# First mixer with its tiles taken in the order sample, first, second, and the last tile's output projection taken by halves

## What was changed

The two passes over the tiles go in the order sample, first, second; the lists of projections that lie beside the tiles keep their places by position. In the second pass the sample's output projection is done within the first prompt tile, in one piece in the second of the two places; the first prompt tile's is done within the second prompt tile, in two parts as before. The second prompt tile's output projection follows the pass, in two halves of 512 columns. Transposes and router products of the sample and the first prompt tile lie between and behind the halves, those of the second prompt tile come last. ScalarE, VectorE and GpSimd take the tiles in the same new order. Cut to its core:

```diff
+ORDER = (2, 0, 1)
...
+            def output_half(t, p):
+
+                w = W[:, p, :].rearrange("p (k n) -> p k n", k=KT)
+                bank = L0.open(pe)
+                for k in range(KT):
+                    last = mm(bank[:, :], zT[:, k, COL[t]:COL[t] + P], w[:, k, :], k == 0, k == KT - 1)
+                L0.close(last)
+                piece_done.append((L0.full.sem, L0.full.made))
...
                 E["z_ready"].wait(pe)
-                for t in range(TILES):
+                for i, t in enumerate(ORDER):
                     n, c = N_TOK[t], COL[t]
                     to_tokens(t, (4, 5, 6))
-                    if t:
-                        for k in range(4):
-                            output_part(t - 1, k)
-                    else:
+                    if not i:
                         for ch in (28, 29):
                             project(ch, background)
+                    elif i == 2:
+                        for k in range(4):
+                            output_part(0, k)
                     E["rot_ready"].wait(pe)
...
                     to_tokens(t, (7,))
-                    if t:
+                    if i == 1:
+                        y_transposed()
+                        for p in range(2):
+                            piece_in[p].wait(pe, 16)
+                        output_sample()
+                    elif i == 2:
                         for k in range(4, 8):
-                            output_part(t - 1, k)
+                            output_part(0, k)
                     finish_half(t, 1)
                 scratch_free.append((L1.full.sem, L1.full.made))
+                flip_x(2)
+                y_transposed()
+                output_half(1, 0)
                 flip_x(0)
-                y_transposed()
-                output_sample()
-                for p in range(2):
-                    piece_done.append((L0.full.sem, L0.full.made))
+                E["router_w"].wait(pe)
+                router_logits(2)
+                output_half(1, 1)
+                router_logits(0)
...
             def experts(l):
-                if l:
-                    flip_x(1)
-                    router_logits(1)
-                else:
-                    E["router_w"].wait(pe)
-                    flip_x(1)
-                    router_logits(0)
-                    flip_x(2)
-                    router_logits(1)
-                    router_logits(2)
+                flip_x(1)
+                router_logits(1)
                 idle_products(14)
                 E["choice_ready"].wait(pe)
...
+            def add_half(t, p):
+
+                bank = L0.take(dve)
+                x = X[:, t, 512 * p:512 * p + 512]
+                tt(x, x, bank[:, :], ALU.add, L0.taken)
...
-                    if t:
-                        add_output(t - 1)
+                    if i == 1:
+                        add_output_sample()
+                    elif i == 2:
+                        add_output(0)
+                take_x(2)
+                add_half(1, 0)
                 take_x(0)
-                add_output_sample()
+                add_half(1, 1)
+                signal(x_ready)
```

More of the change, by code:

```diff
@@ L272, in trunk @@
                  "list_ready", "blocks_ready", "qkn_ready", "state_done",
-                 "hn_out", "tail_rows_clear", "router_w", "blank", "masked", "conv_used", "out_ready", "small_ready", "rows_diag", "rows_wide", "hss_act", "y_done", "gates_ready", "out_taken"]
+                 "hn_out", "tail_rows_clear", "router_w", "blank", "masked", "conv_used", "out_ready", "small_ready", "rows_diag", "rows_wide", "hss_act", "y_done", "gates_ready"]
         E = {n: ev(n) for n in names}
@@ L407, in output_part @@
                     y_transposed()
-                    if t:
-                        E["out_taken"].wait(pe)
-                    elif not side.filled:
-                        for p in range(2):
-                            piece_in[p].wait(pe, 16)
                     side.emptied(pe)
@@ L533, in layer_ab @@
                 E["z_ready"].wait(pe)
-                for t in range(TILES):
+                for i, t in enumerate(ORDER):
                     n, c = N_TOK[t], COL[t]
-                    beside = BESIDE[t]
+                    beside = BESIDE[i]
                     to_tokens(t, (1, 2, 3))
@@ L570, in layer_ab @@
                     half(t, 1, lambda h: qT[0][:, h, :n], lambda h: kT[0][:, h, :n], 24)
-                    if not t:
+                    if not i:
                         for ch in (30, 31):
@@ L704, in layer_c @@
                 for p in range(2):
[L705 to L710, removed]
+                    output_half(1, p)
             def own(bank, h, o, w):
@@ L1085, in beside @@
                         projected(c, background)
-                for t in range(TILES):
+                for i, t in enumerate(ORDER):
                     n = N_TOK[t]
-                    to_tokens(t, (1, 3), free=t == 0)
-                    beside(BESIDE[t][0])
+                    to_tokens(t, (1, 3), free=i == 0)
+                    beside(BESIDE[i][0])
                     E["ein_ready"].wait(act)
@@ L1097, in layer_ab @@
                     E["p_ready"].mark(act.nop())
-                    beside(BESIDE[t][1])
-                    beside(BESIDE[t][2])
+                    beside(BESIDE[i][1])
+                    beside(BESIDE[i][2])
                     scores_T(n)
                     y_squares(n, 0, GAM[0])
-                    beside(BESIDE[t][3])
+                    beside(BESIDE[i][3])
                     y_T(t, 0)
                 E["z_ready"].mark(act.nop())
-                for t in range(TILES):
+                for i, t in enumerate(ORDER):
                     n = N_TOK[t]
                     to_tokens(t, (5,), free=False)
-                    if not t:
+                    if not i:
                         for c in (28, 29):
@@ L1121, in layer_ab @@
                     y_T(t, 1)
+                for t in (2, 0):
+                    x_ready.wait(act)
+                    squares(t)
+                take_x(0)
             def layer_c(nb):
@@ L1211, in experts @@
             def experts(l):
[L1212 to L1232, removed]
+                rows_for_experts(2)
+                act.wait_ge(states_out, l + 1)
+                rows_for_experts(0)
+                x_ready.wait(act)
+                squares(1)
+                take_x(1)
+                rows_for_experts(1)
                 E["exp_in"].wait(act)
@@ L1443, in add_output @@
                     tt(x, x, banks[6 + p][:, :], ALU.add)
-                if t == 0:
-                    signal(E["out_taken"])
                 signal(x_ready)
+            def add_half(t, p):
+                bank = L0.take(dve)
+                x = X[:, t, 512 * p:512 * p + 512]
+                tt(x, x, bank[:, :], ALU.add, L0.taken)
             def add_output_sample(lane=L0):
@@ L1709, in layer_c @@
                 for p in range(2):
-                    bank = L0.take(dve)
-                    x = X[:, 1, 512 * p:512 * p + 512]
-                    tt(x, x, bank[:, :], ALU.add, L0.taken)
+                    add_half(1, p)
                 signal(x_ready)
@@ L1850, in take_logits @@
                                               in1=rb[:n, :], op0=ALU.mult, op1=ALU.add), side.taken)
[L1852 to L1862, removed]
+                take_logits(2)
+                take_logits(0)
+                take_x(1)
+                take_logits(1)
                 signal(small_used)
@@ L2200, in _ @@
             for f in range(2):
-                for t in range(TILES):
+                for t in ORDER:
                     n, h = N_TOK[t], slice(4 * f, 4 * f + 4)
@@ L2214, in _ @@
             for l in range(2):
-                for t in (1,) if l else range(TILES):
+                for t in ORDER[2 * l:]:
                     norm_tile(t)
```

## The program it belongs to

```python
h = rmsnorm(x, norm_mix[layer])
out, c1, n1, m1, s1 = ab_mixer(h, pos, ab_w_in[j], ..., mc[j], mn[j], mm[j], rs[j])
x = x + out
h = rmsnorm(x, norm_ffn[layer])
x = x + hier_moe(h.reshape(b * t, d), ...)

def ab_mixer(...):
    qa, ka, va, oa, ia, fa, qb, kb, vb, gb = split_cols(h @ w_in, AB_SPLITS)
    ya, c1, n1, m1 = mlstm_scan(qa, ka, va, ig, lf, ...)
    ya = rmsnorm(ya, norm_a) * jax.nn.sigmoid(to_heads(oa, H_A).astype(f32))
    qb = rotary(...); kb = rotary(...)
    yb, s1 = retention_scan(qb, kb, to_heads(vb, H_B).astype(f32), ...)
    yb = rmsnorm(yb, norm_b) * jax.nn.silu(to_heads(gb, H_B).astype(f32))
    y = jnp.concatenate([merge_heads(ya), merge_heads(yb)], axis=-1)
    return y @ w_out, c1, n1, m1, s1

def hier_moe(x, ...):
    p_grp = jax.nn.softmax(xf @ w_grp + b_grp)      # the router: every token must be known
    ...                                             # top-1 group, then top-2 of its experts
    hb = jax.nn.silu(xb @ w_gate[e]) * (xb @ w_up[e])
    return hb @ w_down[e]
```

## Baseline

| what | value |
|---|---|
| median of 3 runs | 1606.95 us |
| the profiled execution's own time | 1605.72 us |
| its span in the profile | 1603.7 us |
| granted TensorE clock, mean | 0.887 of full |
| TensorE (PE) busy | 1247.0 us, 78% |
| VectorE (DVE) busy | 547.2 us, 34% |
| ScalarE (ACT) busy | 247.2 us, 15% |
| HBM read | 450.08 MB, 283 GB/s over the span |
| chain that ended last, by engine | PE 50%, DMA 37%, DVE 8% |

### One profiled run, no edit

The page is one execution under the profiler, slowest core; times in us unless marked ns, Lnnn a source line. Parts: engine busy times, 40 slices in busy tenths (PEclk is TensorE's granted clock), DMA queues, the critical chain, the costliest instruction groups (busy, mean ns, idle before and its releaser), DMA issues.

```text
span 1603.7 us, 26028 instructions
## 1 busy us (share of the span) xinstructions
PE 1247.0 (78%) x10832; PEld 822.0 (51%) x10832; DVE 547.2 (34%) x1327; ACT 247.2 (15%) x619; POOL 69.5 (4%) x106
## 2 busy tenths in 40 slices
PE   8998979776676677576999887898776676577675
PEld 6776746443343344343676675675543444344342
DVE  1033444432131132133255676553522232132132
ACT  2122113110110110011122302203100110010011
POOL 2000102000000000001000101001000000000000
PEclk9999798987897888888999899997986898887897
DMA  9741114899999999999243000116699999999995
GB/s 283 178 106 59 60 59 169 345 426 425 425 429 426 425 426 426 427 425 368 79 157 108 1 15 1 53 41 243 270 425 425 425 428 426 425 428 427 427 424 217
DMA packets 61179, 454.28 MB, mean 283 GB/s; under 512 B 5552, under 2 KB 6096, under 8 KB 28224
## 3 DMA queue, kind: packets, MB, share of 16 engines
q1 hardware_dynamic: 59216, 448.87, 69.6%
q0 software_dynamic: 1904, 4.58, 1.1%
HBM read 450.08 MB, written 3.35 MB: 283 GB/s over the span
## 4 chain that ended last, share of the span: by engine, by line
PE 50%; DMA 37%; DVE 8%; issue 2%; ACT 2%; SPq 1%; DVEq 0%; POOL 0%; ACTq 0%; POOLq 0%
PE bank L303 48%; DMA W<-in_moe_w_up 36%; PE bank L306 2%; DVE W L1285 1%; DVE TM L1285 1%; SPq L2114 1%; DVE zT L1285 1%; DVE HN L1285 1%; DVE HN L1305 0%; DVE HT L1285 0%; DVE zT L1961 0%; DMA X<-in_x_prompt 0%; DVE W L1305 0%; DVE TM L1294 0%; DVE X L1285 0%
## 5 line engine op out<-in xcount | busy, mean ns | idle before, releaser
L303 PE MATMUL bank<-W,zT 128*32 128x256 f32 (+1 forms) x6400 | 529.1, 463 | 192.6 <-DMA W<-in_moe_w_up 161.6
L303 PEld LDWEIGHTS bank<-W,zT 128*32 128x32 f32 (+1 forms) x6400 | 266.1, 131 | 418.8 <-issue 303.9
L303 PE MATMUL bank<-HT,W 128*128 128x294 f32 x896 | 230.5, 417 | 3.7 <-ACT zT L1038 2.8
L303 PEld LDWEIGHTS bank<-HT,W 128*128 128x128 f32 x896 | 171.0, 192 | 58.7 <-issue 4.3
L1961 DVE TENSOR_TENSOR zT<-zT,bank 64x256 f32<-64x256 f32 x64 | 27.0, 423 | 425.5 <-ACT zT L1252 425.4
L1972 DVE COPY zT<-bank 32x256 f32<-32x256 f32 x128 | 53.3, 416 | 164.1 <-PE bank L303 162.1
L303 PE MATMUL bank<-const,zT 64*128 64x64 f32 (+3 forms) x320 | 46.8, 284 | 68.9 <-DVE zT L1961 68.0
L303 PE MATMUL bank<-W 128*128 128x128 f32 (+1 forms) x632 | 84.6, 290 | 11.8 <-DVEq L1300 6.6
L303 PE MATMUL bank<-zT,HN 128*128 128x128 f32 x768 | 91.1, 278 | 0.3 <-DVE zT L1918 0.3
L303 PE MATMUL bank<-zT 32*32 32x32 f32 (+5 forms) x488 | 76.6, 366 | 18.3 <-DVE zT L1972 16.5
L303 PEld LDWEIGHTS bank<-zT,HN 128*128 128x128 f32 x768 | 87.3, 192 | 6.8 <-issue 5.8
(11 more groups left out here) (242 smaller groups left out, 950.0 us busy)
## 6 DMA issues: line engine op xcount, KB each, us to landing
W<-in_moe_w_down SPq DMA_DIRECT2D x64, 2048.0 KB, 22.7
W<-in_moe_w_gate SPq DMA_DIRECT2D x64, 2048.0 KB, 18.2
W<-in_moe_w_up SPq DMA_DIRECT2D x64, 2048.0 KB, 22.7
W<-in_ab_w_in SPq DMA_DIRECT2D x8, 2048.0 KB, 16.2
W<-in_c_w_in SPq DMA_DIRECT2D x8, 2048.0 KB, 13.9
W<-in_ab_w_out SPq DMA_DIRECT2D x2, 2048.0 KB, 7.9
W<-in_c_w_out SPq DMA_DIRECT2D x2, 2048.0 KB, 8.1
const<-in_const SPq DMA_DIRECT2D x1, 1470.5 KB, 24.1
```

Source lines behind the costliest of these rows:

```text
L303: return nc.tensor.matmul(out, lhsT, rhs, start=start, stop=stop)
```

## Measured

The kernel now needs 0.52% more time.

The changed kernel takes 1615.63 us, the median of 5 runs (1613.61 to 1619.12), against 1607.19 us before (5 runs, 1606.48 to 1609.87): a ratio of 1.0052, with a 95% interval of 1.0034 to 1.0070. It is 8.4 us slower, and the interval is 5.5 to 11.3 us of 1607.

What follows compares the result with a forecast made beforehand. TensorE's own program, broken by waits for VectorE, was taken to bound the stretch up to the router. Terms -1 - 3.4 + 10.5 + 1.5 = +7.6 us gave 1614.5 us, range 1607 to 1620.

Steps and rivals of the forecast that it cites:

- The step that a delay of the router passes to the end one to one: Router to expert stream: whatever delays the router delays the stream of experts and the end by as much.
- The end of the pass: Behind the second pass: two halves of about 7.1 us replace the sample's 3.66 us, +10.5 us; uncovered add, squares, transposes +1.5 us.
- The second tile taken in the second pass: Two output parts of about 7.1 us go, the sample's 3.7 us comes: about 1 us and 3.4 us back.
- The last tile of the second pass: Third tile, now 128 tokens with the same two output parts, the second formerly 10.16 us at lower clock: counted even.
- The first tile of the second pass and the first pass: First pass counted as even; the first tile of the second pass has no term of its own in the sum.
- The way to an end not slower: Fewer exposed waits, third tile's second part at 7.1 us (-3 us), sample first saving some 4 us: about 1607.5 us.

## Review

### Why the prediction was right

The forecast was 1614.5 us (1607 to 1620), slower; measured were 1615.63 us. The direction and the main cause were right. That the point came within 1.1 us is partly luck: one saving in the sum was 3.5 us too large, the passes over the tiles gave 2.9 us that had not been counted, and two smaller terms were 0.7 us off each.

The main cause: the output projection of the last tile taken cannot be laid into a later tile, so it stands behind the pass, on the path to the router, which starts the stream of expert weights. With a 128-token tile last, that is 14.2 us (two halves of 7.1 us) where the 32-token sample needed 3.66 us; the stretch from the end of the pass to the router's last product grew from 11.8 to 23.1 us. With both halves computed twice that stretch grew by another 15.2 us. With half of each half's steps moved into a place inside the pass where TensorE had come to wait, that stretch was 16.8 us, 6.3 us shorter, and the kernel took 1607.75 us, against 1607.44 us for the kernel before on the same chip: the loss was gone.

- **The step that a delay of the router passes to the end one to one** (the first weights in, the DMA engines waiting): it held. After the change the first experts' weights were in at least 5 us before TensorE came to them. In the six traces, of both kernels and four variants, the first expert begins between 289.80 and 315.40 us; from there to the end of the span it was 1313.6 to 1314.0 us in four of them and 1318.8 to 1318.9 us in two, whether the start was early or late. The trace of the changed kernel is one of the two. That its delay up to the first expert, 8.56 us, is so near the 8.4 us between the medians is in part chance.
- **The end of the pass, +10.5 us of products and 1.5 us of uncovered add, squares and transposes, 12 us:** measured +11.3 us, 10.6 us of products and 0.7 us for the rest, so the 1.5 us were about twice too much. TensorE waited about 1 us for VectorE before the first half and 0.8 us before the last router product; all else there is products and transposes.
- **The second tile taken in the second pass, -4.4 us** (1 us from the place beside VectorE's rotation, where an output part went; 3.4 us from the shorter product in the tile's other place): mis-sized; it measured -0.9 us. The forecast took the products of that tile at the durations they had before. Without work beside the rotation TensorE waited 7.15 us, and its granted clock, at 0.50 when the wait began, stayed there to about 227 us, so that the products behind the wait took longer (the attention scores 2.05 us against 1.13 us). With products that nothing reads in that place the clock was back by 218 us and the tile was 3.3 us shorter, 4.2 us under before: the forecast's size. The kernel then took 1611.91 us, still slower than before. The Trainium skill, in "TensorE: Matmul & The Clock Gate", section "What's actually happening", says that the gate has two levels, half and full, set by how busy the engine has been; the trace agrees (0.50 and 1.00, with mixed stretches only where it changed).
- **The last tile of the second pass, even:** measured -1.0 us. 128 tokens in place of 32 made its inner part 2.0 us longer (7.2 against 5.2 us between the rotated heads' transposes and those for the last column group), and the second output part ran at 7.11 us where the old one, 10.16 us, had the clock at 0.50 up to about 259 us.
- **The first tile of the second pass and the first pass, even:** measured -3.5 us and +1.6 us, together -1.9 us. In the second pass the stretch from the sample's rotated heads to the next projection took 5.3 us against 8.6 us for 128 tokens: the score products are 0.41 us in place of 1.13 us and VectorE's steps 0.3 us in place of 0.7 us. About 1.4 us of that is the clock and not the size, since before it fell to 0.50 there, and 128 tokens at full clock took 7.2 us. Nor is the 1.6 us in the first pass the order's own price: in the trace of the kernel with both halves computed twice, whose instructions up to the end of the passes are the changed kernel's, the clock was less at 0.50 in the first pass (0.83 against 0.61 over 160 to 170 us, 1.00 against 0.71 over the next ten) and fell in the second instead (0.50 over 194 to 196 us); the first pass took 90.1 us in place of 93.5 us and the first tile of the second 31.7 us in place of 28.6 us. The two together, 121.8 and 122.2 us against 124.0 us before, are the number to keep.
- **The way to an end not slower** (-3 us from a part at full clock, some 4 us from the sample going first in both passes): both pieces came in part. The full clock did come, and longer work in the same tile took most of it; the sample first gave 1.9 us. They did not suffice against 11.3 us at the end of the pass, and would not have without the 3.3 us that the clock cost, as the 1611.91 us show.

So the sum of 7.6 us met 6.8 us in the stretch that the change touches (-0.9, -1.0, -1.9 and +11.3 us, and -0.7 us between the router and the first expert; 0.54 us of this last is a wait that only the trace of before has, and what ended it is not shown). A further 1.7 us lay ahead of the first pass, where the change leaves all but the order of three small transposes as it was. Behind the first expert the profiled execution had 5.0 us more, 2.7 us of them in the second mixer; the runs scatter over some 5 us, and these are not explained by the change.

The order within the end mattered too: with both halves together and the router's first tiles behind them the kernel took 1619.98 us. By the traces ScalarE's 4.15 us of scaling for the experts then stood ahead of the last tile's squares and copy, where they lie beside the second half in the changed kernel.

### What to carry to other kernels

The tile that goes last in this pipelined pass pays for its closing product in the open; in such a pass, what to put last is judged by that product's length (14.2 us against 3.66 us here) as much as by the pass itself (3.8 us gained in the four stretches of the two passes). Before accepting such an end, look which contraction steps of the closing product have their operands early: four of eight were ready a whole pass ahead, and a wait of 7.15 us stood empty for them. Time given back by taking work out of a wait is to be counted at the clock that the engine will have after the wait.

### What the runs showed of the hardware that was not expected

- A wait filled with 14 products whose result nobody reads made the tile around it 3.3 us shorter than in the same kernel with TensorE waiting (23.2 against 26.4 us), with the clock at 1.00 from about 218 us in place of about 227 us. The medians are 3.7 us apart (1611.91 and 1615.63 us), with overlapping intervals.
- The kernel's first 40 products, the same instructions in all six traces, took 7.42 us before, 6.71 us after, and 6.46 to 6.81 us in the experiments. In all five traces of changed kernels the clock then fell to 0.50 between 15 and 18 us, in the one trace of before it did not, and the first pass began at 86.2 to 87.8 us against 84.6 us. In the trace after, the first 16 products of the projection (from 15.69 us) took 5.68 us against 4.13 us before, nearly all of the 1.7 us. With one trace of before, whether this is chance stays open.
- ScalarE took about 2.06 us to scale a tile's rows into the experts' order (4.15 us for the sample's and the first tile's) and 1.06 us for the squares of a tile of the same 1024 elements a row. By the traces that is what made the place of the router's tiles matter.
